# Gated expert rows, the scaled residual on TensorE and the layer boundary in halves

### Which function is being tuned?

```python
for l in range(DEPTH):                                   # DEPTH = 2
    u = x * (1.0 + scale1) + shift1
    h = token_mixer(u, ...)
    x = layer_norm(ALPHA * x + gate1 * h, ln1_g[l], ln1_b[l])
    u = x * (1.0 + scale2) + shift2
    h = grouped_moe(u, w_router, b_router, w1[l], w3[l], w2[l])
    x = layer_norm(ALPHA * x + gate2 * h, ln2_g[l], ln2_b[l])

def expert_block(xb, e):
    return (silu(xb @ w1[e]) * (xb @ w3[e])) @ w2[e]     # float32
```

### What does the change do?

- Each block's rows are multiplied by the channel gate as well as by the slots' gates, and split after that (`split_y`, three operations in place of two).
- The scaled tokens are added to `moe_sum` by TensorE, as four products with ALPHA times the identity, in the middle of the expert loop, which becomes two loops.
- The last block's rows are copied, gated, split and combined in halves of 512 channels, the high part by ScalarE.
- Statistics and normalization read `moe_sum` from PSUM; before layer 1 ScalarE normalizes the second half of the channels. The square root stands ahead of the copies of the early sums; the second early sum goes behind turn1.
- turn1 of layer 1 has fixed banks (0, 1, 6, 7), and the tokens are split per bank in four pieces in place of two. The output is stored in halves.

```diff
-    uses = [] if ("sum", 4) in order else [(("sum", 4), "act"), (("sum", 5), "act")]
+    early = ("sum", 4) not in order
+    uses = [(("sum", 4), "act")] if early else []
     uses += [(("turn1", i), "act" if i % 2 == 0 else "dve") for i in range(KD // 2)]
+    uses += [(("sum", 5), "act")] if early else []
...
+TURN_BANK = {("turn1", 0): 0, ("turn1", 1): 1, ("turn1", 2): 6, ("turn1", 3): 7}
+
+
+def place_banks(l):
+
+    uses, fixed = USES[l], {**FIXED_BANK, **(TURN_BANK if l else {})}
...
+                for h in range(2):
+                    cols = slice(h * HALF, (h + 1) * HALF)
+                    sp.wait_ge(ln2_done, (DEPTH - 1) * TT + 2 * t + h + 1)
+                    sp.dma_start(out[t * P:(t + 1) * P, cols], x_tok[:, t, cols]).then_inc(out_done, 16)
+            sp.wait_ge(out_done, 16 * 2 * TT)
...
+                if l:
+                    pool.wait_ge(moe_ready, 2 * TT * (l - 1) + 1)
                 lower_unit(l, 0)
...
-            def split_unit(l, m):
+            def split_unit(l, m, chunks=range(CHUNKS)):
...
-                for n in (4, 5) if l else ():
-                    copy_sum(l, n)
                 if l:
                     deviation(l - 1, 2)
+                    act.wait_ge(shift_ready, l)
+                    for t in range(TT):
+                        nc.scalar.activation(x_tok[:, t, HALF:D], moe_sum[t][1][:], ACT.Identity, bias=shift_ln[:, t:t + 1],
+                                             scale=rstd[:, t:t + 1]).then_inc(ln2_by_act, 1)
+                    copy_sum(l, 4)
+                    split_unit(l, 0, range(2, 3))
+                def tokens_rounded(i):
+
+                    after_drain(act, l, ("turn1", i))
+                    k = slice(2 * i, 2 * i + 2)
+                    nc.scalar.activation(u_hi[:, k, :], u_ch[:, k, :], ACT.Copy).then_inc(u_hi_ready, 1)
...
-                    after_drain(act, l, ("turn1", 2 * h))
-                    after_drain(act, l, ("turn1", 2 * h + 1))
-                    k = slice(h * MT, (h + 1) * MT)
-                    nc.scalar.activation(u_hi[:, k, :], u_ch[:, k, :], ACT.Copy).then_inc(u_hi_ready, 1)
+                    tokens_rounded(2 * h)
+                    tokens_rounded(2 * h + 1)
+                if l:
+                    copy_sum(l, 5)
+                    split_unit(l, 0, range(3, CHUNKS))
                 split_unit(l, 1)
+                if l == 0:
+                    act.wait_ge(tokens_in, 16 * 2)
+                    nc.scalar.activation(alpha_ident[:], ident[:], ACT.Copy, scale=ALPHA).then_inc(alpha_ready, 1)
...
-                            ins = nc.scalar.activation(y_two[q * BLOCK:(q + 1) * BLOCK, h * HALF:(h + 1) * HALF],
-                                                       ps_y[h * BLOCK:(h + 1) * BLOCK, :], ACT.Copy)
-                        ins.then_inc(y_copied, 1)
+                            nc.scalar.activation(y_two[q * BLOCK:(q + 1) * BLOCK, h * HALF:(h + 1) * HALF],
+                                                 ps_y[h * BLOCK:(h + 1) * BLOCK, :], ACT.Copy).then_inc(y_copied, 1)
...
+                for h in range(2):
+                    cols = slice(h * HALF, (h + 1) * HALF)
+                    act.wait_ge(tail_gated, 2 * l + h + 1)
+                    nc.scalar.activation(y_parts[0][:, cols], y_gated[:, cols], ACT.Copy).then_inc(tail_hi, 1)
                 if l < DEPTH - 1:
-                    split_unit(l + 1, 0)
+                    split_unit(l + 1, 0, range(2))
...
-                    dve.wait_ge(u_hi_ready, 2 * l + (h + 1))
-                    k = slice(h * MT, (h + 1) * MT)
-                    v.tensor_tensor(u_lo[:, k, :], u_ch[:, k, :], u_hi[:, k, :], ALU.subtract).then_inc(u_lo_ready, 1)
+                    for i in (2 * h, 2 * h + 1):
+                        dve.wait_ge(u_hi_ready, MT * l + i + 1)
+                        k = slice(2 * i, 2 * i + 2)
+                        v.tensor_tensor(u_lo[:, k, :], u_ch[:, k, :], u_hi[:, k, :], ALU.subtract).then_inc(u_lo_ready, 1)
...
-                def split_y(b, hi_count):
+                def split_y(b, gated_count, hi_count):
 
                     dve.wait_ge(gates_summed, b)
-                    dve.wait_ge(y_copied, b)
-                    v.tensor_scalar(y_parts[0][:], y_two, slot_gate[:, 0:1], None, ALU.mult).then_inc(y_split, 1)
+                    dve.wait_ge(y_copied, 2 * b)
+                    v.scalar_tensor_tensor(out=y_gated, in0=y_two, scalar=slot_gate[:, 0:1], in1=gate_row[:, 1, :],
+                                           op0=ALU.mult, op1=ALU.mult).then_inc(y_split, 1)
+                    dve.wait_ge(y_split, gated_count)
+                    v.tensor_copy(y_parts[0][:], y_gated).then_inc(y_split, 1)
                     dve.wait_ge(y_split, hi_count)
-                    v.scalar_tensor_tensor(out=y_parts[1][:], in0=y_two, scalar=slot_gate[:, 0:1], in1=y_parts[0][:],
-                                           op0=ALU.mult, op1=ALU.subtract).then_inc(y_split, 1)
+                    v.tensor_tensor(y_parts[1][:], y_gated, y_parts[0][:], ALU.subtract).then_inc(y_split, 1)
...
-                split_y(b, dve.snap(2 * b + (2 * l - 1)))
-
-                dve.wait_ge(x_step, 2 * TT * (l + 1))
-                for t in range(TT):
-                    for h in range(2):
-                        dve.wait_ge(moe_ready, 2 * TT * l + (2 * t + h + 1))
-                        ins = residual(l, moe_sum[t][h], 1, t, h)
+                dve.wait_ge(gates_summed, b)
+                dve.wait_ge(y_split, dve.snap(3 * b - 3))
+                for h in range(2):
+                    cols = slice(h * HALF, (h + 1) * HALF)
+                    dve.wait_ge(y_copied, dve.snap(2 * b + (h - 1)))
+                    v.scalar_tensor_tensor(out=y_gated[:, cols], in0=y_two[:, cols], scalar=slot_gate[:, 0:1], in1=gate_row[:, 1, cols],
+                                           op0=ALU.mult, op1=ALU.mult).then_inc(tail_gated, 1)
+                for h in range(2):
+                    cols = slice(h * HALF, (h + 1) * HALF)
+                    dve.wait_ge(tail_hi, 2 * l + h + 1)
+                    v.tensor_tensor(y_parts[1][:, cols], y_gated[:, cols], y_parts[0][:, cols], ALU.subtract).then_inc(tail_lo, 1)
+
+                for h in range(2):
+                    for t in range(TT):
+                        dve.wait_ge(moe_ready, 2 * TT * l + (TT * h + t + 1))
+                        ins = v.bn_stats(stats[:, t, h, :], moe_sum[t][h][:])
                 then(l, ins)
                 norm_stats()
+                dve.wait_ge(ln_std, 3 * l + 2 + 1)
+                then(l, v.reciprocal(rstd[:], std[:]))
                 if l < DEPTH - 1:
-                    norm_rows(l, 2, x_tok, None, None, None, ln2_done)
+                    v.scalar_tensor_tensor(out=shift_ln[:], in0=aggr[:, :, 0], scalar=-1.0, in1=rstd[:],
+                                           op0=ALU.mult, op1=ALU.mult).then_inc(shift_ready, 1)
+                    for t in range(TT):
+                        v.tensor_scalar(x_tok[:, t, 0:HALF], moe_sum[t][0][:], aggr[:, t, 0:1], rstd[:, t:t + 1],
+                                        ALU.subtract, ALU.mult).then_inc(ln2_done, 1)
                 else:
-                    norm_rows(l, 2, x_tok, row_buf[:, 0, :], row_buf[:, 1, :], 48 * l + 64, ln2_done)
+                    dve.wait_ge(rows_in, 48 * l + 64)
+                    for t in range(TT):
+                        for h in range(2):
+                            cols = slice(h * HALF, (h + 1) * HALF)
+                            ins = v.scalar_tensor_tensor(out=x_tok[:, t, cols], in0=moe_sum[t][h][:], scalar=aggr[:, t, 0:1],
+                                                         in1=row_buf[:, 0, cols], op0=ALU.subtract, op1=ALU.mult)
+                        then(l, ins)
+                        for h in range(2):
+                            cols = slice(h * HALF, (h + 1) * HALF)
+                            v.scalar_tensor_tensor(out=x_tok[:, t, cols], in0=x_tok[:, t, cols], scalar=rstd[:, t:t + 1],
+                                                   in1=row_buf[:, 1, cols], op0=ALU.mult, op1=ALU.add).then_inc(ln2_done, 1)
...
+                    def early_sum(n):
+
                         ps = open_bank(l, ("sum", n))
                         unit_loaded(pe, l, UNIT[l][("ada", n)])
                         partial_sums(w_raw(UNIT[l][("ada", n)]), ps)
+
+                    early_sum(4)
                     turn1(l)
+                    early_sum(5)
...
-                def combine(last=None):
-
-
-                    for n, part in enumerate(y_parts):
-                        if last is not None:
-                            pe.wait_ge(y_split, last[n])
+                def combine():
+
+                    for part in y_parts:
                         for t in range(TT):
                             for h in range(2):
+                                mm(moe_sum[t][h][:], picked[:, t * P:(t + 1) * P], part[:, h * HALF:(h + 1) * HALF],
```

(71 more changed lines are left out.)

### What does the profiler show before the change?

One profiled execution on the slowest core, in us unless ns is written; L12 is line 12 of the kernel. 1 busy time (PEld: TensorE's weight loads), 2 busy tenths in 40 slices (PEclk: granted clock), 3 DMA queues, 4 the chain that ended last, 5 costly groups with the idle time before them and its releaser, 6 DMA issues.

```text
span 1342.4 us, 22957 instructions
## 1 busy us (share of the span) xinstructions
PE 1245.5 (93%) x9088; PEld 977.2 (73%) x9089; DVE 627.3 (47%) x1268; ACT 452.8 (34%) x603; POOL 565.8 (42%) x261
## 2 busy tenths in 40 slices
PE   5999999999999999889969999999999799999983
PEld 2898999999976655445539989999999575555541
DVE  0285888352137223223352858791248553333325
ACT  1534334346523212112134442434564132122111
POOL 3687866677930000000036978768689000000000
PEclk8899999999998999999989999999999799999998
DMA  9877675656559799999937567645463679999992
GB/s 353 287 255 251 218 274 200 251 188 228 209 201 409 281 420 423 423 423 420 405 126 268 196 215 268 239 152 181 165 216 110 258 313 406 422 419 424 422 423 102
DMA packets 113830, 384.07 MB, mean 286 GB/s; under 512 B 4640, under 2 KB 4896, under 8 KB 104544
## 3 DMA queue, kind: packets, MB, share of 16 engines
q1 hardware_dynamic: 111776, 371.82, 72.0%
q0 software_dynamic: 1984, 11.27, 2.3%
HBM read 382.03 MB, written 1.05 MB: 285 GB/s over the span
## 4 chain that ended last, share of the span: by engine, by line
PE 80%; DMA 12%; DVE 4%; ACT 2%; SPq 1%; issue 1%; DVEq 0%; ACTq 0%
PE bank L1427 41%; PE bank L1642 14%; DMA ring<-in_w 9%; PE bank L1666 7%; PE bank L1424 6%; PE bank L1400 3%; PE bank L1602 2%; PE bank L1619 2%; DMA ring<-in_w_ada 2%; PE bank L1515 1%; ACT shared L775 1%; DMA ring<-in_w_in 1%; PE bank L1654 1%; PE bank L1390 1%; DVE x_tok L934 1%
## 5 line engine op out<-in xcount | busy, mean ns | idle before, releaser
L518 POOL TENSOR_TENSOR w_lo<-ring,w_hi 128x1024 fp32r<-128x1024 f32 x224 | 549.3, 2485 | 455.2 <-ACT w_hi L655 438.2
L655 ACT ACTIVATE w_hi<-ring 128x1024 fp32r<-128x1024 f32 x224 | 227.9, 1054 | 364.0 <-PE bank L1427 150.3
L1427 PE MATMUL bank<-u_hi,w_hi 128*128 128x256 f32 x1152 | 332.2, 288 | 7.0 <-DVE u_lo L969 2.9
L1427 PE MATMUL bank<-u_lo,w_hi 128*128 128x256 f32 x1152 | 328.5, 285 | 0.0
L1427 PE MATMUL bank<-u_hi,w_lo 128*128 128x256 f32 x1152 | 328.4, 285 | 0.0
L1642 PE MATMUL bank<-ring,shared 128*64 128x256 f32 x2240 | 250.4, 380 | 14.6 <-DMA ring<-in_w 14.6
L1642 PEld LDWEIGHTS bank<-ring,shared 128*64 128x64 f32 x2240 | 160.3, 137 | 113.5 <-DMA ring<-in_w 25.8
L1427 PEld LDWEIGHTS bank<-u_hi,w_hi 128*128 128x128 f32 x1152 | 223.6, 194 | 15.3 <-issue 5.5
L1427 PEld LDWEIGHTS bank<-u_lo,w_hi 128*128 128x128 f32 x1152 | 223.7, 194 | 0.6 <-issue 0.5
L1427 PEld LDWEIGHTS bank<-u_hi,w_lo 128*128 128x128 f32 x1152 | 223.7, 194 | 0.0
L881 DVE SCALAR_TENSOR_TENSOR bank<-shared,chan_sb,bank 128x256 f32<-128x256 f32 x464 | 183.8, 480 | 0.3
(11 more groups left out here) (220 smaller groups left out, 1540.8 us busy)
## 6 DMA issues: line engine op xcount, KB each, us to landing
ring<-in_w SPq DMA_DIRECT2D x96, 2048.0 KB, 19.0
ring<-in_w_in SPq DMA_DIRECT2D x28, 2048.0 KB, 10.7
ring<-in_w_ada SPq DMA_DIRECT2D x24, 2048.0 KB, 8.1
ring<-in_w_gate SPq DMA_DIRECT2D x12, 2048.0 KB, 8.9
ring<-in_w_branch SPq DMA_DIRECT2D x12, 2048.0 KB, 7.9
ring<-in_w_o SPq DMA_DIRECT2D x4, 2048.0 KB, 9.1
shared<-in_rows POOLq DMA_DIRECT2D x3, 1024.0 KB, 5.0
row_buf<-in_rows POOLq DMA_DIRECT2D x3, 1024.0 KB, 7.6
```

The costliest lines, as they stand in the source:

```text
L518: nc.gpsimd.tensor_tensor(w_lo[:, u % RAW, chunk(c), :], w_raw(u)[:, chunk(c), :], w_hi[:, m % 2, chunk(c), :], ALU.subtract).then_inc(w_l ...
L655: nc.scalar.activation(w_hi[:, m % 2, chunk(c), :], w_raw(u)[:, chunk(c), :], ACT.Copy).then_inc(w_hi_ready, 1)
L1427: ins = mm(banks[i][:, j * T:(j + 1) * T], w[:, k, at_m * P:(at_m + 1) * P], a[:, k, :], **flags)
```

### What were the times without the change?

| what | value |
|---|---|
| median of the timed runs | 1338.51 us (1338.22 to 1338.81) |
| profiled execution: its time, its span | 1344.15 us, 1342.4 us |
| TensorE busy | 1245.5 us, 93% of the span |
| VectorE, ScalarE, GpSimd busy | 627.3, 452.8, 565.8 us |
| share of the last-ending chain: TensorE, DMA, VectorE, ScalarE | 80%, 12%, 4%, 2% |
| one early sum on TensorE (turned behind turn1 by the change) | 1.85 us |
| VectorE idle before a block's gate branch product, a typical TensorE-bound block | 3.48 us |
| end of the last expert's matmuls to end of the span | 1320.88 to 1342.4 us |

### Did it help?

Change in run time: -0.4%.

The changed kernel took 1333.14 us (median of 7 runs, 1329.75 to 1336.35), the kernel before 1338.38 us beside it (7 runs, 1336.48 to 1342.37): ratio 0.996, 95% interval [0.9945, 0.9975]. In a second set, on one chip, it was 1332.12 against 1339.15 us, ratio 0.9949 [0.9935, 0.9963]. So it is faster, by 5 to 7 us, where 13 were forecast; the time lies 2 us above the forecast's range of 1321 to 1331.

The account below looks back on a forecast made before the run. Two serial chains between engines, at the layer boundary and at the kernel's end, were taken to decide: 1338.5 - 7.4 - 5.8 = 1325.3 us, with small additions elsewhere. Predicted 1325.5 us, range 1321 to 1331.

Parts of the forecast that it names:

- The end of the kernel: After the last expert's copy in the kernel: the shorter chain, with the last rows in eight half operations, saves 5.8 us.
- Earlier start of layer 1's first product: At the boundary between the layers: the product starts near 697.0 us instead of 704.39, 7.4 us earlier.
- The statistics: At the layer boundary: the last statistics end about 6.1 us after the expert's copy starts, against 12.3.
- The next load waits for that product, so the gain carries through: Behind layer 1's first product: the next weight load is tied to it, so the 7.4 us gained there is kept.
- The added TensorE work was free: Expert loops: four products with the scaled identity cost 3.4 us per layer; a deep queue of loads absorbs it in both.
- The longer split on VectorE was free: Expert blocks: about 1.25 us more VectorE work each fits in its 3.5 us idle before the gate branch's product.

### Why was the prediction wrong?

The main cause: more than half of what the change had gained at the layer boundary was given back within the next 45 us, because the row constants of layer 1 (3.15 MB, four transfers that GpSimd issues: gate rows and other rows of the layer) are now still being moved when the next weight load is issued, and both want the same DMA engines. With these transfers issued before GpSimd's low parts of the first weight unit, and those low parts held until the tiny operation of the normalization that they delayed is through, the changed kernel took 1324.5 us instead of 1332 to 1333, in a set in which the kernel before took 1338.9. The trace shows both costs gone: the load took 8.1 us instead of 10.3 to 11.5, the tiny operation 0.16 us instead of 1.58.

Below, "unit 9" is the second input weight unit of layer 1, and times "after the copy" count from ScalarE's copy of layer 0's last expert rows. Two figures joined by "and" are two traces of one kernel.

- **The end of the kernel: right.** 5.8 us were forecast. From the last block's copy to the end of the span the kernel before takes 21.5 and 22.2 us in two traces, the changed one 15.8 and 15.7: 5.7 to 6.5 us less. The 21.5 is a trace with a faster clock there (0.99 against 0.80 over the first 8.7 us); compared at 0.80 it is 6.4 to 6.5 us.
- **Earlier start of layer 1's first product: mechanism right, size too large.** 7.4 us earlier were forecast; measured from the copy it is 4.8 and 6.1 us (20.7 against 15.9 and 14.6). The statistics ended as forecast. Not foreseen were 1.4 us in which a 128x2 operation of VectorE stood behind GpSimd, and, in one of the traces, some 1.2 us because the early sum of the conditioning product that now stands ahead of layer 1's first product ran at a granted clock of 0.61 (3.03 us; 1.92 us at 1.00 in the second trace of the changed kernel).
- **"The next load waits for that product, so the gain carries through": this step failed.** Up to the issue of unit 9's load it held: the issue came 34.0 us after the copy in the kernel before, and 27.8 and 26.4 in the changed one, 6.2 and 7.6 us sooner. Part of that was luck: the product itself took 11.7 and 11.6 us at a granted clock of 1.00, in the kernel before 13.1 us at 0.87. But behind the issue the gain did not carry. TensorE starts unit 9 48.4 to 49.0 us after the copy in the kernel before and 44.4 to 44.5 in the changed one, and at the end of the two units behind, the changed kernel is ahead by 2.0 to 3.0 us alone (71.7 and 72.2 against 69.2 and 69.7).
- **What happened in its place: the load ran into the row constants.** GpSimd issues the row constants behind its fourth low part of the first weight unit, and that went later, so they are issued 20.4 us after the copy instead of 15.4. The distance between the two issues shrank from 18.6 to 7.4 and 6.1 us. Distance and load go together: issued 25 us behind the rows the load took 8.2 us, 7.4 us behind 10.3, 6.1 us behind 11.5, 3.9 us behind 13.1. In the changed kernel the last of the four row transfers landed at 714.9 us, 4.8 us after the load's issue (710.1), and in the first 2.5 us behind that issue not one packet of the load was moved, while the row constants' packets filled 97.6% of the engines' time; in the kernel before they had all landed 8.1 us ahead of it. The Trainium skill, page "DMA: Bandwidth & Descriptors", section "Issuing engines are not separate DMA queues", says that transfers started by different engines run on the same 16 DMA engines and interleave. The traces agree that they share the engines, but in that stretch the later transfer got no even share: it stood almost wholly behind the earlier ones.
- **The clock added to it.** With the load late, TensorE idled 3.6 to 6.4 us ahead of unit 9 in the changed kernel and in the variants with GpSimd held back and without the products with the scaled identity, and the next 12.7 to 13.1 us ran at a granted clock of 0.87, 0.82, 0.80 and 0.78, the lower the longer the idle time; where it idled 1.3 to 1.8 us (the kernel before, the variants with the rows ahead) the clock stayed at 1.00. The two units behind take 24.7 to 25.8 us in the one case and 23.3 in the other. With both costs removed the kernel is ahead by 9.1 to 9.6 us at the end of these units.
- **The added TensorE work was free: right.** The four products with the scaled identity take 3.6 us per layer. Without them the kernel took 1333.15 us, beside 1332.12 with them. In both layers they stand ahead of a stretch in which TensorE waits for queued weight loads; they only shorten that wait.
- **The longer split on VectorE was free: right.** In layer 1's experts VectorE is busy 87.3 us instead of 68.7, and the stage takes 221.9 us, before 222.1.

The stages together give 2.0 to 3.0 + 5.7 to 6.5, about 8 to 9 us; the medians give 5.2 and 7.0. What the remaining 1 to 4 us are is not settled, but no other stretch shows a cost of the change. In the kernel before and then in the changed one, two traces each, the experts' stage of layer 0 takes 229.9 and 228.3, then 229.5 and 229.5 us, the stretch from the end of those two units to layer 1's experts 356.5 and 356.9, then 357.0 and 355.0, and layer 1's experts 208.5 and 208.2, then 208.3 and 208.6 (stages of experts from the first to the last copy of their rows). Ahead of layer 0's experts single traces of one kernel differ by more than what is missing (the first such copy at 453.8 and 448.8 us in the kernel before, at 452.8 and 452.2 in the changed one), so two traces cannot tell a small cost there from such differences.

### What carries over to other kernels?

When a chain is shortened, look at what does not move with it: a transfer that is issued behind another engine's work keeps its place, or goes later, and the load that the shorter chain brings forward can run into it. Before such a gain is booked, write the issue times of all transfers around the new start beside each other, and ask for the constants at the moment their buffers come free. The price of a small operation on the chain may depend on what the other engines do at that moment: here one on 128x2 elements took from 0.16 to 3.20 us, by what GpSimd was doing. Holding GpSimd back until it was through made its low parts begin 8.0 instead of 3.7 us after the copy, and the product behind them still started sooner.

### What did the runs show that was not expected?

- A scalar_tensor_tensor on 128x2 elements with both inputs in SBUF took 0.16 us with GpSimd idle, and 0.88, 1.58 and 3.20 us when GpSimd's tensor_tensor on SBUF was running, each time up to the end of a back-to-back pair of them (3.20 us spans the rest of one and all of the second). The Trainium skill, page "SBUF — State Buffer", section "Who interferes with whom", says that a VectorE instruction with two SBUF inputs contends with a GpSimd instruction that reads SBUF, and that the order of issue decides which of the two blocks. The waits of 0.88 and 1.58 us agree: the operation began while the second of the pair was running and ended with it. The one of 3.20 us began during the first and went on through the second, which started after it; there the measurement is what counts. The statistics read from PSUM in the same window kept their pace (four in 2.49 us).
- Two costs hid each other. With the tiny operation freed alone the time changed by 0.2 us, with the row constants ahead alone by 2.1, with both together by some 7 to 8 (ratio 0.9891 against 0.9949). About 1 us of that is a faster clock at the boundary in the trace with both, as far as one trace tells.
- The same instructions run at different granted clocks from run to run where TensorE has short idle gaps, and here that is worth 2.5 us. From the end of layer 0's last mixer product to the first copy of an expert's rows, the router's stage among it, six traces take 55.6 us at a mean granted clock of 0.91, and two take 53.1 us at 0.97. The kernel before is in both groups (55.63 and 53.10 us), and so are the changed kernel and its variants (five and one). In the router's stage the clock was 0.66 in the first trace of before (402 to 417 us) and 1.00 in the second (397 to 412.5 us). 2.5 us is half of what the medians of the change differ by.
